# A two-layer decoder step: expert rows handled one by one, with nine row slots and two weight buffers

## The chip, the cores and the metric

The kernel runs on one core of one Trainium2 chip. The metric is the time of one launch on the device, in microseconds (us), lower being better. PE is the matrix engine, VectorE (DVE in the rows) does elementwise work and reductions, ScalarE (ACT) activations, POOL issues the gathers, SP issues most other transfers.

## What is computed

One inference step for 288 tokens of width 1024: 256 prompt tokens (tiles 0 and 1 of 128) and 32 sample tokens (tile 2). There are two layers. Layer 0 mixes with a chunked gated MLP, layer 1 with a short gated convolution; behind each mixer stands a product-key expert layer. All is in float32. Cut to the part that costs most, for one token x of a layer:

```python
q = (rms_norm(x) @ w_query).reshape(HEADS, 2, 128)     # 8 heads
s = einsum('hpd,hpkd->hpk', q, sub_keys)               # 128 keys a side
sv, si = top_k(s, 16)                                  # 16 best of each side
cv, ci = top_k(sv[:, 0, :, None] + sv[:, 1, None, :], 16)
idx = si[:, 0][ci // 16] * 128 + si[:, 1][ci % 16]     # 16 experts a head
g = softmax(cv)
a = gelu(einsum('hkd,d->hk', expert_u[idx], rms_norm(x)))
x = x + einsum('hk,hkd->d', g * a, expert_v[idx])
```

So each token reads 128 expert rows a layer, u and v beside each other, 8 KB in all. A last norm gives the output; the normalised v rows of the sample tokens and the convolution states are outputs too.

## The kernel before

**Items.** An item is one of the 128 picks (head and rank) of a tile: one indirect transfer of 128 rows of 8 KB, 1 MB, into one slot of `uvring`, which has RING = 8 slots. Tile 2 has only 32 tokens and is folded: four heads side by side on the partitions, so it has 32 items. That makes 2 x (128 + 128 + 32) = 576 items, in 288 pairs. POOL (line 552) issues them in order; it waits for the head's indices (`routed`) once per head, and for the release of the slot (item n - RING, by `v_tensor` or `v_vector`).

**What is done with an item.** `dot` (line 1090, VectorE) multiplies the u half with the token and sums, writing the product over the u half. `gelus` (line 833, ScalarE) takes the pair's two sums. `weights` (line 1098, VectorE) multiplies them with the gate and the reciprocal of the softmax's sum. `diagonals` (line 838, ScalarE) scales the identity by that weight, one column per token (for tile 2 the `fold` matrix), and `weigh` on PE (line 582) multiplies the diagonal with the v half, adding in two PSUM banks over the whole tile; its end releases the slot. Some items of tile 0 (ON_VECTOR, 36 in all) are added on VectorE instead, by `add_v` (line 1107), straight onto x.

**Turns.** Each engine's program is a loop over turns p, one pair each. VectorE's turn is: dot(2p), weights(p-1), dot(2p+1), add_v(p-1), then its planned steps. ScalarE's is diagonals(p-1), gelus(p), planned steps. PE's is weigh(2p-2), weigh(2p-1), planned steps. After a tile's last pair `add_sum` (line 1119) adds the sum onto x, at turn END + 2.

**The plan.** `plan_steps` (line 231) lays the dense work (norms, projections, mixers, queries, scores) and the routing (nine parts for two heads, on VectorE, and an exp on ScalarE) into turns when the program is built. Each step has a cost in us, each engine has room per turn (ROOM), a routing part has a turn by which it is due (`due`, line 226), and a step goes no earlier than what it needs. What has to come before the first item stands in `ahead`, turn -1: the whole mixer of layer 0 for tile 0, the first scores and the routing of head 0. `recip` is the last step of a routing.

**Weights.** All dense weights are cut into chunks of 1 MB ([128, 8, 256]). There are four passes (layer 0 tile 0; layer 0 tiles 1 and 2; layer 1 likewise), 112 chunks in all: eight for v, eight for u, eight for out, eight for the queries in each pass of layer 0. They go through `wring` with WRING = 3 buffers. SP's `load_chunk` (line 494) waits until chunk n - WRING has been used (CHUNK_AFTER, by the PE group that used it), PE's `chunk` (line 577) waits for the landing. SP issues in program order: x of tile 0, the identity, chunks 0 to 2, x of tiles 1 and 2, then chunk after chunk, with the other loads hooked behind certain chunks: the four halves of the layer norm's gain and bias behind chunks 5 to 8 (into slots 0 and 1 of `uvring`, as `ln_full`, not yet used by items), eight constants behind chunk 9, eight small loads behind chunk 10, further gains, keys and layer-norm halves later.

```python
for p in range(TURNS):                       # VectorE
    if p < PAIRS:       dot(2 * p)
    if 1 <= p <= PAIRS: weights(p - 1)
    if p < PAIRS:       dot(2 * p + 1)
    if 1 <= p <= PAIRS: add_v(p - 1)
    ...                                      # add_sum at END + 2
    for k in PLAN["DVE"].get(p, []): do(k)
```

## Time and profile before

| | before |
|---|---|
| median of 3 runs | 1852.9 us (1848.88 to 1854.17) |
| the profiled execution | 1849.32 us, of which the span 1847.5 us |
| granted TensorE clock, mean | 0.957 |
| PE, VectorE, ScalarE, POOL busy | 83%, 63%, 22%, 36% of the span |
| bytes moved | 734.98 MB, mean 398 GB/s |
| expert rows (q0), other loads of SP (q1) | 604.02 MB, 127.92 MB |
| items and chunks | 576 gathers, 112 chunk loads |

The profile is of one execution, 3.6 us under the median. Its page has busy shares by engine; a table of forty equal slices of the span with the transfer rate of each; the transfer queues; the chain of work that ended last; and groups of instructions with the mean time of one and what ended the idle time before them. A matmul's own busy time is partly modelled, so a busy PE isn't PE at its peak; and idle time on an engine that isn't the bound costs nothing.

### The profile page before, as it was taken

Reading aid. Unit: us, or ns where it says so; the run is one execution under the profiler, and the core shown is the slowest. Engines: PE = TensorE matmul, PEld = TensorE weight load, DVE = VectorE, ACT = ScalarE, POOL = GpSimd, SP = SyncE. Lnnn points to the kernel's source line nnn. Section 1 sums busy time; section 2 is a strip of 40 time slices with the busy share of each in tenths; the row PEclk is TensorE's granted clock in tenths of the full one; section 3 lists DMA queues with packets and bytes.
Section 4 is the critical chain, followed back from the end, with each engine's and each line's share of the span. In section 5 each row is a group of like instructions: output and inputs, shape, how many; then the busy total and the mean of one; then the engine's idle time right before and its main releaser. Section 6 shows DMA issues by size and latency. Waiting matters only on the chain.

```text
span 1847.5 us, 17661 instructions
## 1 busy us (share of the span) xinstructions
PE 1539.1 (83%) x5880; PEld 864.9 (47%) x5880; DVE 1162.8 (63%) x2913; ACT 412.5 (22%) x1211; POOL 663.3 (36%) x580
## 2 busy tenths in 40 slices
PE   7986998998966998987777699889977777777776
PEld 6884656754832675743232177447533232222211
DVE  1337556766579656668887555666788865555554
ACT  1102231113122312222222121132222321111121
POOL 0003333333334333335444443333444444444442
PEclk9998998998988999999999999989999999999999
DMA  8779999999999999999999999999999999999996
GB/s 322 262 258 394 382 396 389 385 413 408 421 420 404 402 421 421 421 419 415 422 400 402 421 416 421 413 416 421 378 421 412 411 422 421 421 421 421 422 396 285
DMA packets 103821, 734.98 MB, mean 398 GB/s; under 512 B 12369, under 2 KB 12881, under 8 KB 15506
## 3 DMA queue, kind: packets, MB, share of 16 engines
q0 software_dynamic: 82944, 604.02, 79.8%
q1 hardware_dynamic: 20018, 127.92, 17.3%
q10 hardware_dynamic: 768, 1.91, 0.3%
q8 instruction: 47, 0.77, 0.2%
q14 instruction: 44, 0.36, 0.0%
HBM read 732.28 MB, written 1.52 MB: 397 GB/s over the span
## 4 chain that ended last, share of the span: by engine, by line
PE 47%; DMA 36%; DVE 11%; issue 3%; ACT 1%; POOL 1%; DVEq 1%; ACTq 0%; POOLq 0%
DMA uvring<-expert_uv_dram,idx 34%; PE psum L590 26%; PE psum L600 11%; DVE uvring L1094 5%; PE psum L704 4%; PE psum L632 3%; DMA wring<-w_chunks_dram 1%; ACT diag L848 1%; POOL uvring L561 1%; PE psum L608 1%; DMA arena<-ln_bias_dram 1%; PE psum L725 1%; DVE x L1115 1%; PE psum L684 0%; PE psum L687 0%
## 5 line engine op out<-in xcount | busy, mean ns | idle before, releaser
L590 PE MATMUL psum<-uvring,diag 128*128 128x512 f32 (+1 forms) x2160 | 1035.4, 625 | 279.2 <-ACT diag L848 258.0
L561 POOL DMA_INDIRECT uvring<-expert_uv_dram,idx x576 | 663.1, 1151 | 1159.9 <-PE psum L590 949.3
L1094 DVE SCALAR_TENSOR_TENSOR uvring<-uvring,xn 128x1024 f32<-128x1024 f32 x576 | 705.1, 1224 | 515.0 <-DMA uvring<-expert_uv_dram,idx 505.4
L590 PEld LDWEIGHTS psum<-uvring,diag 128*128 128x128 f32 (+1 forms) x2160 | 388.8, 189 | 851.2 <-issue 436.0
L600 PEld LDWEIGHTS psum<-xT,wring 128*128 128x128 f32 x2304 | 295.5, 192 | 31.0 <-issue 26.9
L848 ACT ACTIVATE diag<-ident,wgt 128x128 f32<-128x128 f32 x476 | 166.7, 394 | 616.8 <-DVE wgt L1102 614.7
L600 PE MATMUL psum<-xT,wring 128*128 128x160 f32 (+1 forms) x2304 | 300.6, 289 | 2.0 <-DMA wring<-w_chunks_dram 1.2
L836 ACT ACTIVATE a_gelu<-a_raw 128x2 f32<-128x2 f32 x288 | 58.5, 203 | 404.5 <-DVE uvring L1094 404.3
L755 ACT ACTIVATE arena<-psum 128x128 f32<-128x128 f32 (+2 forms) x164 | 47.9, 304 | 229.3 <-PE psum L600 155.2
L704 PE MATMUL psum<-wring,arena 128*128 128x256 f32 x384 | 86.9, 382 | 0.7 <-issue 0.6
L704 PEld LDWEIGHTS psum<-wring,arena 128*128 128x128 f32 x384 | 72.1, 190 | 17.5 <-issue 8.0
L1102 DVE SCALAR_TENSOR_TENSOR wgt<-a_gelu,erec,gate 128x2 f32<-128x2 f32 x288 | 62.4, 217 | 0.3 <-ACT a_gelu L836 0.3
L632 PE MATMUL psum<-wring,xT 128*128 128x256 f32 x256 | 60.0, 393 | 0.8 <-ACT xT L773 0.8
L632 PEld LDWEIGHTS psum<-wring,xT 128*128 128x128 f32 x256 | 50.0, 197 | 12.1 <-issue 4.8
L1094 DVE DVE_READ_ACCUMULATOR uvring<-uvring,xn 128x1 f32 x576 | 47.0, 82 | 0.0
L1115 DVE SCALAR_TENSOR_TENSOR x<-uvring,wgt,x 128x1024 f32<-128x1024 f32 x36 | 46.0, 1279 | 0.0
L836 ACT ACT_TABLE_LOAD x30 | 38.5, 1283 | 9.6 <-DVE uvring L1094 9.1
L1076 DVE TENSOR_TENSOR x<-x,psum 128x256 f32<-128x256 f32 (+1 forms) x24 | 9.9, 413 | 47.3 <-PE psum L704 47.3
L848 ACT ACTIVATE diag<-fold,wgt 128x32 f32<-128x32 f32 x64 | 17.1, 314 | 76.0 <-DVE wgt L1102 72.4
L1002 DVE BATCH_NORM_STATS2 stats<-arena 128x6 f32<-128x512 f32 (+1 forms) x12 | 7.4, 676 | 35.0 <-ACT arena L755 35.0
L622 PE MATMUL psum<-ident,xn 128*128 128x128 f32 (+1 forms) x96 | 14.5, 304 | 14.9 <-DVE xn L993 14.9
L830 ACT ACT_TABLE_LOAD x19 | 24.4, 1283 | 0.3
(90 smaller groups left out, 626.6 us busy)
## 6 DMA issues: line engine op xcount, KB each, us to landing
wring<-w_chunks_dram SPq DMA_DIRECT2D x112, 1024.0 KB, 9.2
uvring<-expert_uv_dram,idx POOLq DMA_INDIRECT x576, 11.0
gain<-gains_dram SPq DMA_DIRECT2D x4, 512.0 KB, 12.5
x<-x_tok_dram SPq DMA_DIRECT2D x2, 512.0 KB, 8.8
uvring<-ln_gain_dram SPq DMA_DIRECT2D x2, 512.0 KB, 6.8
uvring<-ln_bias_dram SPq DMA_DIRECT2D x2, 512.0 KB, 7.8
keys<-sub_keys_dram SPq DMA_DIRECT2D x2, 512.0 KB, 8.6
keys<-sub_keys_dram SPq DMA_DIRECT2D x1, 1024.0 KB, 6.8
```

Of the source, the lines that this page charges most:

```text
L561: pool.indirect_dma_start(uvring[:, n % RING, :], None, expert_uv, bass.IndirectOffsetOnAxis(ap=idx[t][:, i:i + 1], axis=0),).then_inc(uv_ ...
L590: mm = nc.tensor.matmul(acc[0:r, c * 512:(c + 1) * 512], diag[:, place % DIAGS, 0:r], uvring[:, n % RING, D + c * 512:D + (c + 1) * 512], ...
L600: mm = nc.tensor.matmul(bank(key, WIDTH[n]), w[:, k, j * P:(j + 1) * P], act[:, k, 0:cols], start=(k == 0), stop=(k == KD - 1))
L632: mm = nc.tensor.matmul(bank(k, WCOLS, ROWS[t]), xT[:, kk, LCOL[t]:LCOL[t] + ROWS[t]], w[:, kk, :], start=(kk == 0), stop=(kk == KD - 1))
L704: mm = nc.tensor.matmul(bank(key, WCOLS, ROWS[t]), act[:, h * KD + kk, LCOL[t]:LCOL[t] + ROWS[t]], w[:, kk, :], start=(h == 0 and kk == 0) ...
L755: nc.scalar.activation(out, bank(key, n, rows), func).then_inc(scalar_read, 1)
L830: nc.scalar.activation(gate[t][:, c], gate[t][:, c], ACT.Exp, accum_out=esum[t][:, h:h + 1]).then_inc(exp_done, 1)
L836: nc.scalar.activation(a_gelu[:, c], a_raw[:, c], ACT.Gelu_apprx_tanh).then_inc(gelu_done, 1)
L848: nc.scalar.activation(diag[:, place % DIAGS, 0:32 if t == 2 else P], src, ACT.Copy, scale=wgt[:, c:c + 1]).then_inc(diag_ready, 1)
L1094: nc.vector.scalar_tensor_tensor(out=uvring[:, slot, 0:D], in0=uvring[:, slot, 0:D], scalar=1.0, in1=xn[t][:, :], op0=ALU.mult, op1=ALU.mu ...
L1102: nc.vector.scalar_tensor_tensor(out=wgt[:, c], in0=a_gelu[:, c], scalar=erec[t][:, i // TOPK:i // TOPK + 1], in1=gate[t][:, i:i + 2], op0 ...
L1115: nc.vector.scalar_tensor_tensor(out=x[t][:, :], in0=uvring[:, n % RING, D:2 * D], scalar=wgt[:, c:c + 1], in1=x[t][:, :], op0=ALU.mult, o ...
```

## The change

- RING goes from 8 to 9 slots, WRING from 3 to 2 buffers; the memory is the same.
- Items are handled singly. VectorE's turn becomes dot(2p), weigh(2p-1), dot(2p+1), weigh(2p), then the additions of items 2p-1 and 2p on VectorE, then the plan. ScalarE takes one gelu per item. `weigh` on VectorE makes the diagonal itself, with one tensor_scalar of two scalars (gelu and gate); for an item added on VectorE it makes the weight. The gates are multiplied by the reciprocal of their sum once per routing, in `recip`.
- PE's turn becomes weigh(2p-1), weigh(2p), plan; the first item of a tile waits for the next turn. `add_sum` comes at END + 1.
- The first six chunks go into slots 2 to 7 of `uvring`, the next two into `wring`, all eight issued at once. Behind them SP issues the layer-norm rows whole, the constants, the small loads and x of tiles 1 and 2, all before the first wait for a used chunk.
- The norms of tiles 1 and 2 stand before the first out step in `ahead`, no longer before the first mix step.

```diff
@@ -37,7 +37,7 @@
 WCOLS = 256
-WRING = 3
+WRING = 2
 LAYER_CHUNKS = [
...
@@ -50,9 +50,11 @@
...
 PASS_CHUNK0 = [sum(len(LAYER_CHUNKS[l]) for l, _ in PASSES[:n]) for n in range(len(PASSES) + 1)]
-RING = 8
+EARLY = 6
+RING = 9
 DIAGS = 8
...
@@ -191,7 +193,7 @@
...
     out += [("ACT", ("exp", l, t, i), 1.8, [("route", l, t, i, 5)]),
-            ("DVE", ("recip", l, t, i), 0.2, [("exp", l, t, i)])]
+            ("DVE", ("recip", l, t, i), 0.5, [("exp", l, t, i)])]
     return out
@@ -237,7 +239,7 @@
...
     ahead = first[:cut] + route_steps(0, 0, 0)
-    at = [k for _, k, _, _ in ahead].index(("mix", 0, 0))
+    at = [k for _, k, _, _ in ahead].index(("out", 0, 0, 0, 0))
     ahead[at:at] = norms
...
@@ -248,7 +250,7 @@
...
     for lt, p in END.items():
-        turn["vdone", *lt] = p + 2
+        turn["vdone", *lt] = p + 1
     by = {k: e for e, k, _, _ in ahead + dense + routing}
...
@@ -479,6 +482,9 @@
...
         block = ctx.enter_context(nc.Block())
+        def early_chunk(c):
+            return uvring[:, 2 + c, :].rearrange("p (k c) -> p k c", k=KD)
         def wait_group(e, key):
...
@@ -493,40 +499,38 @@
...
                 l = 0 if n < PASS_CHUNK0[2] else 1
-                of = n - [p for p in PASS_CHUNK0 if p <= n][-1] + LAYER_CHUNK0[l]
-                if n >= WRING:
+                c, r = n - max(p for p in PASS_CHUNK0 if p <= n), n - EARLY
+                if r >= WRING:
                     kind, what = CHUNK_AFTER[n - WRING]
...
                         wait_group(sp, what)
-                sp.dma_start(wring[:, n % WRING, :, :], w_chunks[of]).then_inc(w_landed[n % WRING], 16)
+                sp.dma_start(wring[:, r % WRING, :, :], w_chunks[LAYER_CHUNK0[l] + c]).then_inc(w_landed[r % WRING], 16)
             sp.dma_start(x[0][:, :], x_tok[0:P, :]).then_inc(x_landed[0], 16)
             sp.dma_start(ident[:, :], ident_c).then_inc(ident_landed, 16)
-            for n in range(WRING):
+            for c in range(EARLY):
+                sp.dma_start(early_chunk(c), w_chunks[c]).then_inc(early_landed[c], 16)
+            for n in range(EARLY, EARLY + WRING):
                 load_chunk(n)
+            for row in range(2):
+                sp.dma_start(ln_full[:, row, :], (ln_gain, ln_bias)[row].partition_broadcast(P)).then_inc(ln_landed, 16)
+            sp.wait_ge(brow_zeroed, 1)
+            for dst, src in (
+                (tril[:, :], tril_c), (smask[:, :, :], smask_c), (wsm[:, :, :], w_s),
+                (brow[0:1, :, :], b_s), (iota[:, :], iota_c), (fold[:, :], fold_c),
+                (convw[:, :, :], conv_w), (state[:, :, :, :], conv_state),
+            ):
+                sp.dma_start(dst, src).then_inc(const_landed, 16)
+            for b in range(SB):
+                sp.dma_start(ws2[SS * b:SS * b + SS, :, :], w_s[0:SS, :, 0:SS]).then_inc(ws2_landed, 16)
             for t in (1, 2):
                 sp.dma_start(x[t][0:ROWS[t], :], x_tok[COL[t]:COL[t] + ROWS[t], :]).then_inc(x_landed[t], 16)
-            for n in range(WRING, PASS_CHUNK0[2]):
+            for n in range(EARLY + WRING, PASS_CHUNK0[2]):
                 load_chunk(n)
-                if 5 <= n < 9:
-                    row, half = (n - 5) % 2, slice((n - 5) // 2 * D, (n - 5) // 2 * D + D)
-                    sp.dma_start(ln_full[:, row, half], (ln_gain, ln_bias)[row][:, half].partition_broadcast(P)
-                                 ).then_inc(ln_landed, 16)
-                elif n == 9:
-                    sp.wait_ge(brow_zeroed, 1)
-                    for dst, src in (
-                        (tril[:, :], tril_c), (smask[:, :, :], smask_c), (wsm[:, :, :], w_s),
-                        (brow[0:1, :, :], b_s), (iota[:, :], iota_c), (fold[:, :], fold_c),
-                        (convw[:, :, :], conv_w), (state[:, :, :, :], conv_state),
-                    ):
-                        sp.dma_start(dst, src).then_inc(const_landed, 16)
-                elif n == 10:
-                    for b in range(SB):
-                        sp.dma_start(ws2[SS * b:SS * b + SS, :, :], w_s[0:SS, :, 0:SS]).then_inc(ws2_landed, 16)
-                elif n == 12:
+                if n == 12:
                     sp.dma_start(gain[:, 1, :], gains[1:2, :].partition_broadcast(P)).then_inc(gain_landed[1], 16)
...
@@ -576,8 +580,12 @@
...
                 c += PASS_CHUNK0[n]
-                pe.wait_ge(w_landed[c % WRING], 16 * (c // WRING + 1))
-                return wring[:, c % WRING, :, :]
+                if c < EARLY:
+                    pe.wait_ge(early_landed[c], 16)
+                    return early_chunk(c)
+                r = c - EARLY
+                pe.wait_ge(w_landed[r % WRING], 16 * (r // WRING + 1))
+                return wring[:, r % WRING, :, :]
             def weigh(n):
@@ -736,10 +744,10 @@
...
             for p in range(-1, TURNS):
-                if 1 <= p <= PAIRS:
-                    for n in (2 * p - 2, 2 * p - 1):
-                        if not VEC[n]:
-                            weigh(n)
+                for n in (2 * p - 2, 2 * p - 1, 2 * p):
+                    if 0 <= n < 2 * PAIRS and not VEC[n] and (n in ITEM0.values()) == (n == 2 * p - 2):
+                        weigh(n)
                 for k in PLAN["PE"].get(p, []):
...
@@ -830,35 +838,18 @@
...
                                              ).then_inc(exp_done, 1)
-            def gelus(p):
-                act.wait_ge(dotted, 2 * p + 2)
-                c = slice(2 * p % (2 * TOPK), 2 * p % (2 * TOPK) + 2)
-                nc.scalar.activation(a_gelu[:, c], a_raw[:, c], ACT.Gelu_apprx_tanh).then_inc(gelu_done, 1)
-            def diagonals(p):
-                act.wait_ge(w_ready, p + 1)
-                for n in (2 * p, 2 * p + 1):
-                    if VEC[n]:
-                        continue
-                    t, place, c = ITEMS[n][1], RANK[n], n % (2 * TOPK)
-                    if place >= DIAGS:
-                        act.wait_ge(v_tensor, place - DIAGS + 1)
-                    src = fold[:, :] if t == 2 else ident[:, :]
-                    nc.scalar.activation(diag[:, place % DIAGS, 0:32 if t == 2 else P], src, ACT.Copy,
-                                         scale=wgt[:, c:c + 1]).then_inc(diag_ready, 1)
+            def gelu(n):
+                act.wait_ge(dotted, n + 1)
+                c = n % (2 * TOPK)
+                nc.scalar.activation(a_gelu[:, c:c + 1], a_raw[:, c:c + 1], ACT.Gelu_apprx_tanh).then_inc(gelu_done, 1)
             act.dma_start(gain[:, 0, :], gains[0:1, :].partition_broadcast(P)).then_inc(gain_landed[0], 16)
...
             for p in range(TURNS):
-                if p == 0:
-                    act.wait_ge(ident_landed, 16)
-                    act.wait_ge(const_landed, 16 * N_CONST)
-                if 1 <= p <= PAIRS:
-                    diagonals(p - 1)
                 if p < PAIRS:
-                    gelus(p)
+                    gelu(2 * p)
+                    gelu(2 * p + 1)
                 for k in PLAN["ACT"].get(p, []):
...
@@ -1086,6 +1077,9 @@
...
                     after(did(nc.vector.reciprocal(erec[t][:, i:i + H], esum[t][:, i:i + H])))
+                    g = gate[t][:, i * TOPK:(i + H) * TOPK].rearrange("p (a b) -> p a b", b=TOPK)
+                    after(did(nc.vector.tensor_tensor(g, g, erec[t][:, i:i + H].unsqueeze(2).to_broadcast([P, H, TOPK]),
+                                                      ALU.mult)))
             def dot(n):
...
@@ -1095,26 +1089,31 @@
...
                     op0=ALU.mult, op1=ALU.mult, accum_out=a_raw[:, c:c + 1]).then_inc(dotted, 1)
-            def weights(p):
-                _, t, i = ITEMS[2 * p]
-                c = slice(2 * p % (2 * TOPK), 2 * p % (2 * TOPK) + 2)
-                dve.wait_ge(gelu_done, p + 1)
-                nc.vector.scalar_tensor_tensor(out=wgt[:, c], in0=a_gelu[:, c],
-                                               scalar=erec[t][:, i // TOPK:i // TOPK + 1],
-                                               in1=gate[t][:, i:i + 2], op0=ALU.mult, op1=ALU.mult
-                                               ).then_inc(w_ready, 1)
-            def add_v(p):
-                for n in (2 * p, 2 * p + 1):
-                    if VEC[n]:
-                        _, t, _ = ITEMS[n]
-                        c = n % (2 * TOPK)
-                        dve.wait_ge(w_ready, p + 1)
-                        if RANK[n]:
-                            dve.wait_ge(v_vector, RANK[n])
-                        nc.vector.scalar_tensor_tensor(
-                            out=x[t][:, :], in0=uvring[:, n % RING, D:2 * D], scalar=wgt[:, c:c + 1], in1=x[t][:, :],
-                            op0=ALU.mult, op1=ALU.add).then_inc(v_vector, 1)
+            def weigh(n):
+                _, t, i = ITEMS[n]
+                c = n % (2 * TOPK)
+                dve.wait_ge(gelu_done, n + 1)
+                if not VEC[n]:
+                    place = RANK[n]
+                    if place >= DIAGS:
+                        dve.wait_ge(v_tensor, place - DIAGS + 1)
+                    nc.vector.tensor_scalar(diag[:, place % DIAGS, 0:32 if t == 2 else P],
+                                            fold[:, :] if t == 2 else ident[:, :], a_gelu[:, c:c + 1],
+                                            gate[t][:, i:i + 1], ALU.mult, ALU.mult).then_inc(diag_ready, 1)
+                else:
+                    nc.vector.tensor_tensor(wgt[:, c:c + 1], a_gelu[:, c:c + 1], gate[t][:, i:i + 1], ALU.mult
+                                            ).then_inc(w_ready, 1)
+            def add_v(n):
+                _, t, _ = ITEMS[n]
+                c = n % (2 * TOPK)
+                dve.wait_ge(w_ready, RANK[n] + 1)
+                if RANK[n]:
+                    dve.wait_ge(v_vector, RANK[n])
+                nc.vector.scalar_tensor_tensor(
+                    out=x[t][:, :], in0=uvring[:, n % RING, D:2 * D], scalar=wgt[:, c:c + 1], in1=x[t][:, :],
+                    op0=ALU.mult, op1=ALU.add).then_inc(v_vector, 1)
             def add_sum(l, t):
@@ -1135,23 +1134,26 @@
...
                     weight_prep()
+            dve.wait_ge(ident_landed, 16)
+            dve.wait_ge(const_landed, 16 * N_CONST)
             for p in range(TURNS):
...
                         dve.wait_ge(xn2_spread, (FOLD - 1) * (l + 1))
-                if p < PAIRS:
-                    dot(2 * p)
-                if 1 <= p <= PAIRS:
-                    weights(p - 1)
-                if p < PAIRS:
-                    dot(2 * p + 1)
-                if 1 <= p <= PAIRS:
-                    add_v(p - 1)
+                for n in (2 * p, 2 * p + 1):
+                    if n < 2 * PAIRS:
+                        dot(n)
+                    if 1 <= n <= 2 * PAIRS:
+                        weigh(n - 1)
+                for n in (2 * p - 1, 2 * p):
+                    if 0 <= n < 2 * PAIRS and VEC[n]:
+                        add_v(n)
                 for lt, end in END.items():
-                    if p == end + 2:
+                    if p == end + 1:
                         add_sum(*lt)
...
```

## Rows read from the trace of the kernel before

**Rows 1.** Page, parts 1 to 3: engines, forty slices, row queue
```profile
PE 1539.1 (83%) x5880; PEld 864.9 (47%) x5880; DVE 1162.8 (63%) x2913; ACT 412.5 (22%) x1211; POOL 663.3 (36%) x580
...
GB/s 322 262 258 394 382 396 389 385 413 408 421 420 404 402 421 421 421 419 415 422 400 402 421 416 421 413 416 421 378 421 412 411 422 421 421 421 421 422 396 285
...
q0 software_dynamic: 82944, 604.02, 79.8%
```

**Rows 2.** Windows: busy us and count by engine, PEclk, DMA share, GB/s
```profile
145.00:158.00 13.00, 0.00 (x0) 0.00 (x0) 8.25 (x32) 1.51 (x3) 1.38 (x2) 0.57 1.01 425
158.00:304.00 146.00, 145.56 (x702) 93.17 (x703) 92.14 (x246) 44.14 (x119) 45.78 (x40) 0.98 0.97 390
304.00:313.00 9.00, 1.82 (x6) 1.04 (x5) 5.71 (x8) 1.28 (x5) 0.00 (x0) 0.67 1.01 421
313.00:420.00 107.00, 107.00 (x518) 69.62 (x517) 75.53 (x180) 16.78 (x53) 36.49 (x32) 0.98 0.98 392
```

**Rows 3.** Timeline in the late streaming: start us, us, instruction
```profile
1519.87 1.23 DVE L1094 SCALAR_TENSOR_TENSOR uvring<-uvring,xn 128x1024 f32<-128x1024 f32 x1 [1.25 <-DMA uvring<-expert_uv_dram,idx]
...
1521.72 3.70 PE L590 MATMUL psum<-uvring,diag 128*128 128x512 f32 x8 [1.28 <-ACT diag L848]
...
1523.98 0.94 POOL L561 DMA_INDIRECT uvring<-expert_uv_dram,idx  x1 [2.07 <-PE psum L590]
```

**Rows 4.** Transfers issued from 1400 to 1700 us
```profile
uvring<-expert_uv_dram,idx POOLq DMA_INDIRECT x120, 10.8
```

**Rows 5.** Timeline around a routing block near 550 us
```profile
548.83 0.94 POOL L561 DMA_INDIRECT uvring<-expert_uv_dram,idx  x1 [0.30 <-issue]
...
556.52 1.97 POOL L561 DMA_INDIRECT uvring<-expert_uv_dram,idx  x1 [6.75 <-PE psum L590]
```

**Rows 6.** Groups by line and form, whole run
```profile
L561 POOL DMA_INDIRECT uvring<-expert_uv_dram,idx x576 | 663.1, 1151 | 1159.9 <-PE psum L590 949.3 <-DVE idx L967 135.8 <-DVE x L1115 42.0
...
L848 ACT ACTIVATE diag<-ident,wgt 128x128 f32<-128x128 f32 x476 | 166.7, 394 | 616.8 <-DVE wgt L1102 614.7 <-PE psum L590 1.9
...
L1102 DVE SCALAR_TENSOR_TENSOR wgt<-a_gelu,erec,gate 128x2 f32<-128x2 f32 x288 | 62.4, 217 | 0.3 <-ACT a_gelu L836 0.3
...
L836 ACT ACTIVATE a_gelu<-a_raw 128x2 f32<-128x2 f32 x288 | 58.5, 203 | 404.5 <-DVE uvring L1094 404.3
...
L1057 DVE TENSOR_SCALAR arena<-arena,convw 128x128 f32<-128x128 f32 x16 | 4.0, 293 | 0.0
```

**Rows 7.** Windows again, the 50 us heaviest on VectorE
```profile
550.00:600.00 50.00, 32.16 (x56) 12.56 (x56) 45.88 (x120) 11.46 (x31) 20.95 (x18) 0.83 1.00 407
```

**Rows 8.** Transfers issued from 94 to 135 us, few others in flight
```profile
wring<-w_chunks_dram SPq DMA_DIRECT2D x9, 1024.0 KB, 4.9
```

**Rows 9.** Chain that ended last, its start, in order of time
```profile
59.13 15.11 PE psum L600 x128
...
85.23 10.63 PE psum L704 x48
```

**Rows 10.** Timeline of the mixing, PE behind VectorE
```profile
81.34 0.76 PE L684 MATMUL psum<-brow,ones 128*128 128x256 f32 x2 [1.84 <-DVE arena L1030]
```

**Rows 11.** Timeline of the start of streaming
```profile
136.22 1.07 POOL L561 DMA_INDIRECT uvring<-expert_uv_dram,idx  x1 [135.77 <-DVE idx L967]
...
158.44 6.33 PE L590 MATMUL psum<-uvring,diag 128*128 128x512 f32 x8 [14.12 <-ACT diag L848]
...
162.49 1.83 POOL L561 DMA_INDIRECT uvring<-expert_uv_dram,idx  x1 [15.80 <-PE psum L590]
```

**Rows 12.** Timeline of the end
```profile
1833.50 7.05 PE L590 MATMUL psum<-uvring,diag 128*32 128x512 f32 x16 [1.64 <-ACT diag L848]
...
1834.18 1.22 DVE L1094 SCALAR_TENSOR_TENSOR uvring<-uvring,xn 128x1024 f32<-128x1024 f32 x1 [1.09 <-DMA uvring<-expert_uv_dram,idx]
```

**Rows 13.** Transfers issued from 404 to 408 us, streaming
```profile
wring<-w_chunks_dram SPq DMA_DIRECT2D x1, 1024.0 KB, 9.5
uvring<-expert_uv_dram,idx POOLq DMA_INDIRECT x2, 16.0
```

5 lines of the change are left out of this document (3 added, 2 removed).

## The prediction, made before the changed kernel was run

> **What bounds the kernel now.** I read the page first. PE is busy 83% of the span and VectorE 63%, and the packets of the row queue q0 alone fill 79.8% of the sixteen transfer engines [rows 1]. So I take transfers as the bound and ask where they run below their own best. Best is 421 GB/s: slices 34 to 38 stand at 421 or 422. A slice is 1847.5/40 = 46.19 us, and its loss is 46.19 x (1 - GB/s / 421). By the GB/s row the losses are: slices 1 to 3 (322, 262, 258): 46.2 us; slices 4 to 8 (394 to 385): 17.4 us; slices 9 to 39: 22.8 us in some ten dips, the deepest 378; slice 40: 14.9 us. Together 101.3 us; 1847.5 less that, 1746.2 us, is what the bytes cost at best, and the change moves the same bytes.
>
> Next, windows by engine, to see who holds the transfers back. From 158 to 304 and 313 to 420 us PE is busy throughout, at 390 and 392 GB/s: there PE is the bound. In the gaps before and between, 145 to 158 and 304 to 313, PE does nothing or nearly nothing although rows are at hand [rows 2]. After 420 us transfers lead, and a dip can only be a ring whose slots are all held.
>
> So what holds a slot? In the late streaming the dots come with the data, and a row of 1 MiB costs 1048576 B / 421 GB/s = 2.49 us, a pair 4.98. The pair's weights are made behind the dot that starts at 1519.87, ScalarE makes two diagonals, PE takes both rows from 1521.72 in 3.70 us, and the gather into the first slot starts at 1523.98, into the second half of 3.70 later [rows 3]. Eight slots turn in 8 x 2.49 = 19.9 us, of which a row flies 10.8 us [rows 4] and is held 9.1 us. Where a routing block stands between the second dot of a pair and the next turn's weights, the hold grows: near 550 us POOL, last busy at 548.83 + 0.94, waits 6.75 us for PE [rows 5]. Such blocks are the dips.
>
> **The change, part by part.**
> *Single rows, one more slot.* On VectorE weigh(n) now stands behind dot(n+1), and weigh(2p) ahead of turn p's routing block. A row landing at 0 has dot n+1 over at 2.49 + 1.3, the diagonal at 4.1, PE from 4.35 to 6.15, and the gather behind it at about 6.5 us. Nine slots turn in 22.4 us, so a row can fly 22.4 - 6.5 = 15.9 us: the store of requests grows by 5.1 us. In steady streaming that buys nothing (421 already); the longer flight only replaces waiting. In a dip it covers the block: 6.75 us of wait against 5.1 us more store, and one row of the pair is let go before the block starts. I take two thirds of the 22.8 us, **-15**; bounds 0 (a dip has another cause) and -22.8.
>
> *Diagonals on VectorE.* ScalarE loses 476 x 394 ns and 64 x 314 ns = 184 us, gains 288 more gelus of 203 ns = 58 us. VectorE loses 62.4 us of weights and gains 540 diagonals. The nearest row is a tensor_scalar of the same shape at 293 ns (bounds 217 ns from the weights, 394 ns from ScalarE) [rows 6]: +158 us, with 36 weights for rows on VectorE and 17 products of gates some 10 us: net +105 us, 63% to 69%. Nothing on average. In the heaviest 50 us VectorE is busy 45.88, with 18 gathers [rows 7]; 9 pairs x 0.33 makes it 48.9 of 50. It still fits, so 0, at worst 2 us there. The new wait is weigh(2p) for gelu(2p), with dot(2p+1) of 1.23 us as its cover; if ScalarE is then in an exp with its table loads, dots queue behind it for up to 2 us, which the ring covers. POOL issues are idle 1159.9 us [rows 6], so a longer one costs flight time only. They do lengthen beside VectorE: 0.94 us alone, 1.97 us at 556.52 [rows 5, 6]. [...]
>
> *Two weight buffers.* Chunk n+2 is asked for when n is used, no longer n+3. With little else in flight a chunk lands in 4.9 us [rows 8]; PE takes 15.11 / 4 = 3.78 us for one of the u stage and 10.63 / 3 = 3.54 us in the out stage [rows 9]. With two buffers the pitch is (4.9 + 3.78) / 2 = 4.34 and (4.9 + 3.54) / 2 = 4.22 us: +0.56 x 8 and +0.68 x 6 (two are loaded while PE mixes), together +8.6. This lies on the path to the first gather.
>
> *Six early chunks, constants moved.* SP now issues the eight v chunks at once and then both layer-norm rows, eight constants, eight small loads and x1, x2, before the first wait. 12.5 MB at about 400 GB/s is over by some 34 us, before chunk 8 is asked for (about 38 us), so nothing is behind them. It takes away the short waits of PE for chunks 7 to 12, about 0.3 to 0.7 us each; I count -1.6, since chunk 8 itself is now asked for only when v chunk 6 is used and lands after v ends.
>
> *Norms of tiles 1 and 2 behind the gates.* They now run while PE does the out stage, whose first sum comes after two chunks of 3.54 us. PE no longer waits for them in the mixing, 1.84 us at 81.34, nor runs slower behind that wait [rows 10]: -3 of the 11.0 us between 74.24 and 85.23 [rows 9], bounds -1.8 and -4. Start together: 8.6 - 1.6 - 3 = **+4**; the first gather goes from 136 to about 140.
>
> *Start of streaming and the tile boundary.* PE waits 14.12 us until 158.44 and then takes two rows in 6.33 us; POOL waits 15.80 us until 162.49; the first gather is at 136.22 [rows 11]. Now row 0 goes ahead of turn 0's routing block, at about 151 (before the +4), and row 2 is taken along: some 2.8 us of PE's own bound work leaves the stretch. The idle of 304 to 313 gives one row, 1.7 us, likewise. **-4.5**, bounds 0 and -8.
>
> *The end.* PE starts its last four rows at 1833.50 and takes 7.05 us; the last dot starts at 1834.18 [rows 12]. Singly, the last but one starts at about 1835.9 and all end by 1839.4: **-1.2**.
>
> Sum: +4 - 15 - 4.5 - 1.2 = -16.7. The profiled execution took 1849.32 us (span 1847.5 and 1.8 around it), so 1832.6; the median is 3.6 above it, 1852.9, which gives **1836**.
>
> **Rivals.**
> *Bytes decide, and the dips are not slots (0.17).* The DMA share is 0.97 to 1.00 in the windows [rows 2, 7], which speaks for it; the 6.75 us wait [rows 5] speaks against. Then +4 - 3 - 1.2 = about 0: 1849 to 1855.
> *Two buffers starve PE (0.13), slower.* While PE is the bound, 146 us pass 40 gathers, 7.3 us a pair and about one chunk each. A chunk must be back in 2 x 7.3 - 4.4 = 10.2 us; it lands in 9.5 [rows 13]. It decides above 10.2. Were it 12, a chunk would cost (12 + 4.4) / 2 = 8.2 us, +0.9 on 35 turns of the two stretches, +31, at the start (6 in place of 4.9 us) +8 more: -17 + 39 = +22, about 1875; at 11, 1859. What speaks against: chunks land in 9.5 us while rows beside them take 16.0 [rows 13], so deeper rows do not push them back. [...]
> *More than forecast (0.10).* All dips and both idles vanish: +4 - 22.8 - 8 - 1.2 = -28, 1825.
> The forecast itself has 0.60.
>
> **How the numbers follow.** 0.3%, 5.6 us, is about what a measurement of this kernel can tell from no change. Faster: the forecast and the larger gain, and 0.03 of the first rival: 0.73. Same: 0.14. Slower: 0.13. The range takes the larger gain at its low end, 1822, and at its high end the first rival whole and the mildest of the second: 1856.
>
> **What would show it.** Right: gathers of 1400 to 1700 us land in about 15.9 in place of 10.8 us at the same 421 GB/s; the 378 to 404 slices behind 420 us rise above 412; POOL's wait for PE falls; the first gather near 140. VectorE at 69%, its diagonals near 0.29 us. Wrong: waits of PE for w_chunks in the streaming, chunk landings above 10.2 us, or slices 9 to 39 as they were.

## The result and the profile after

| | before | after |
|---|---|---|
| median of 20 runs each | 1850.0 us | 1855.1 us |
| ratio | | 1.0025 (1.0015 to 1.0035) |
| span of the profiled execution | 1847.5 us | 1849.3 us |
| first gather issued | 136.2 us | 146.0 us |
| first gather to the dot of row 96 | 350.8 us | 343.2 us |
| dot of row 96 to dot of row 575 | 1347.1 us | 1348.0 us |
| last dot to the end | 13.3 us | 12.1 us |

The kernel became 0.25% slower; the forecast was 0.9% faster. I cut the span at the first gather and at the starts of two dots (rows 96 and 575), read from the timeline. So each part of the forecast has its own row: the start +9.8 (forecast +4), the streaming up to row 96 -7.6 (-4.5), everything behind it +0.9 (-15), the end -1.2 (-1.2). ("Row" here and below is an item, one gather of 128 expert rows.) The two profiled executions differ by 1.8 us in their spans, the medians by 5.1, because the profiled execution of after was its fastest, 4.0 us under its median, and that of before 0.7 under.

Parts 1 to 3 of the page of after, the answer to [rows 1]; q8 and q14 are of the kind "instruction" there:

```profile
PE 1562.0 (84%) x5880; PEld 850.6 (46%) x5880; DVE 1268.5 (69%) x3220; ACT 286.5 (15%) x959; POOL 653.3 (35%) x580
...
GB/s 326 218 225 380 421 380 391 393 416 421 421 420 422 402 421 421 420 421 421 421 414 385 421 421 421 421 408 421 419 415 417 408 418 422 421 422 421 413 420 226
...
q0 software_dynamic: 82944, 604.02, 79.2%
...
q8 instruction: 47, 0.77, 0.2%
q14 instruction: 47, 0.39, 0.1%
```

By the forecast's own measure the dips did go: the loss of slices 9 to 39 against 421 GB/s fell from 22.8 to 12.7 us. Slice 40, though, is at 226 in place of 285. Windows over the end of the transfers of after (busy us and count by engine, PEclk, DMA share, GB/s) show what it hides:

```profile
1821.00:1824.00 3.00, 2.42 (x7) 0.55 (x6) 1.46 (x4) 0.20 (x1) 0.14 (x1) 1.00 1.02 423
1824.00:1827.00 3.00, 2.42 (x7) 0.36 (x5) 1.44 (x3) 0.20 (x1) 0.00 (x0) 1.00 0.94 385
1827.00:1830.00 3.00, 1.51 (x4) 0.36 (x4) 1.60 (x4) 0.20 (x1) 0.00 (x0) 1.00 0.14 57
1830.00:1833.00 3.00, 2.44 (x6) 0.36 (x4) 1.99 (x4) 0.21 (x1) 0.00 (x0) 1.00 0.06 25
1833.00:1837.00 4.00, 2.87 (x7) 0.61 (x7) 2.20 (x6) 0.41 (x2) 0.00 (x0) 1.00 0.06 25
```

A share of 0.06 is one engine of sixteen (1/16). Of the last row fifteen parts have landed at 1828.8 us and the sixteenth at 1837.2: one engine works eight microseconds longer, and the last four rows wait for it. In before all sixteen stop together:

```profile
1827.00:1830.00 3.00, 1.77 (x5) 0.49 (x6) 1.59 (x4) 0.53 (x2) 0.00 (x0) 1.00 0.99 410
1830.00:1833.00 3.00, 1.85 (x5) 0.31 (x3) 1.75 (x5) 0.20 (x1) 0.00 (x0) 1.00 0.75 311
1833.00:1836.00 3.00, 2.50 (x6) 0.69 (x7) 1.54 (x4) 0.80 (x4) 0.00 (x0) 1.00 0.02 8
```

In the traces a row's semaphore counts sixteen landings (1152 for the 72 rows of each slot in before), as I read it one part for each transfer engine: while the last part of the last row alone was out, the share stood at 0.06. This is my own reading of these counts in after (us; each line one row's slot, the first of its sixteen parts, the fifteenth, the last):

```
slot       first     15th      last      step of the last
a          1578.03   1580.69   1586.12
b          1580.52   1583.18   1588.62   2.50
c          1583.01   1586.07   1592.04   3.42
d          1585.49   1588.41   1594.55   2.51
e          1587.96   1590.90   1597.03   2.48
```

Fifteen parts are in when the last is 5.4 to 6.1 us away, and the dot waits for all sixteen: those behind a, b and c start 0.02 to 0.03 us after the last part. In before the last comes 0.0 to 1.0 us behind the fifteenth (medians of each 100 us; single rows up to 2.3 us behind row 96), in after 2.8 to 7.6 us from 800 us on. The late engine goes at the pace of the others, 2.48 to 2.51 us a row, and loses 0.93 us in one step. VectorE shows the same step (timeline of after; the released dots):

```profile
1586.14 1.23 DVE L1088 SCALAR_TENSOR_TENSOR uvring<-uvring,xn 128x1024 f32<-128x1024 f32 x1 [0.96 <-DMA uvring<-expert_uv_dram,idx]
...
1588.64 1.22 DVE L1088 SCALAR_TENSOR_TENSOR uvring<-uvring,xn 128x1024 f32<-128x1024 f32 x1 [1.00 <-DMA uvring<-expert_uv_dram,idx]
...
1592.07 1.23 DVE L1088 SCALAR_TENSOR_TENSOR uvring<-uvring,xn 128x1024 f32<-128x1024 f32 x1 [1.93 <-DMA uvring<-expert_uv_dram,idx]
```

Where only rows are read (450 to 544), such a step, of 3.41 to 3.44 us, comes behind rows 477, 509 and 541: once in 32 rows. From row 456 to 536, 16 rows take 39.8 us throughout in before; in after 39.8 or 40.7.

What happens at these steps stands in the same trace. Beside the start of packets of 8 KB on the instruction queue q14, one every 80.5 us, I put the landing of the last part that comes late (my reading of both lists, after, in us):

```
q14 packet starts    1509.5    1590.0    1670.5    1751.0
late landing         1511.59   1592.04   1672.61   1753.03
behind row           445       477       509       541
```

At the start the two weight buffers are seen at once. PE's waits of after, whole run (in before 1.2 us in all stand against w_chunks), and the chain of after in order of time, the answer to [rows 9]:

```profile
PE psum L608 <- DMA wring<-w_chunks_dram: 22.4, 17, 4.2
...
PE psum L712 <- DMA wring<-w_chunks_dram: 6.6, 5, 2.0
```

```profile
43.38 3.85 PE psum L608 x32
47.24 4.92 DMA wring<-w_chunks_dram
52.21 3.85 PE psum L608 x32
...
68.64 7.57 DMA wring<-w_chunks_dram
76.25 3.84 PE psum L608 x32
80.09 0.43 PE psum L692 x2
...
87.68 3.71 PE psum L712 x16
91.40 4.98 DMA wring<-w_chunks_dram
96.42 7.25 PE psum L712 x32
103.69 7.05 DMA wring<-w_chunks_dram
...
146.00 1.08 POOL uvring L565
```

And the new group on VectorE, with the waits of POOL, the answer to [rows 6]:

```profile
L565 POOL DMA_INDIRECT uvring<-expert_uv_dram,idx x576 | 653.1, 1134 | 1167.6 <-PE psum L598 972.0 <-DVE idx L958 145.6 <-issue 37.8
...
L1101 DVE TENSOR_SCALAR diag<-ident,a_gelu,gate 128x128 f32<-128x128 f32 x476 | 163.6, 344 | 52.4 <-ACT a_gelu L844 52.2
```

### The profile page after: what moved, and what is told of

Same layout as the page of the kernel before. It is cut to its first block, busy times and chain, and to the rows that moved or that the text cites. A ratio compares the mean times of both kernels' runs of the same rounds, so it can differ in the third digit from the quotient of the medians.

```text
span 1849.3 us, 17962 instructions
## 1 busy us (share of the span) xinstructions
PE 1562.0 (84%) x5880; PEld 850.6 (46%) x5880; DVE 1268.5 (69%) x3220; ACT 286.5 (15%) x959; POOL 653.3 (35%) x580
## 4 chain that ended last, share of the span: by engine, by line
DMA 45%; PE 40%; DVE 7%; issue 6%; DVEq 2%; POOL 1%; ACT 0%; SPq 0%; POOLq 0%
DMA uvring<-expert_uv_dram,idx 37%; PE psum L598 20%; PE psum L608 11%; DMA wring<-w_chunks_dram 7%; PE psum L712 3%; PE psum L640 3%; DVE diag L1101 1%; DVE uvring L1088 1%; PE psum L616 1%; POOL uvring L565 1%; PE psum L692 1%; PE psum L695 1%; DVE x L1114 0%; DVEq L910 0%; DVE ti L915 0%
## 5 line engine op out<-in xcount | busy, mean ns | idle before, releaser
L598 PE MATMUL psum<-uvring,diag 128*128 128x512 f32 (+1 forms) x2160 | 1053.9, 625 | 233.7 <-DVE diag L1101 225.6
L565 POOL DMA_INDIRECT uvring<-expert_uv_dram,idx x576 | 653.1, 1134 | 1167.6 <-PE psum L598 972.0
L598 PEld LDWEIGHTS psum<-uvring,diag 128*128 128x128 f32 (+1 forms) x2160 | 374.0, 186 | 837.9 <-DVE diag L1101 468.6
L608 PE MATMUL psum<-xT,wring 128*128 128x160 f32 (+1 forms) x2304 | 306.5, 291 | 23.2 <-DMA wring<-w_chunks_dram 22.4
L608 PEld LDWEIGHTS psum<-xT,wring 128*128 128x128 f32 x2304 | 298.6, 194 | 57.7 <-DMA wring<-w_chunks_dram 33.4
L844 ACT ACTIVATE a_gelu<-a_raw 128x1 f32<-128x1 f32 x576 | 114.5, 203 | 1112.3 <-DVE uvring L1088 1107.8
L1101 DVE TENSOR_SCALAR diag<-ident,a_gelu,gate 128x128 f32<-128x128 f32 x476 | 163.6, 344 | 52.4 <-ACT a_gelu L844 52.2
L712 PEld LDWEIGHTS psum<-wring,arena 128*128 128x128 f32 x384 | 71.5, 190 | 26.1 <-DMA wring<-w_chunks_dram 10.3
L640 PE MATMUL psum<-wring,xT 128*128 128x256 f32 x160 | 36.3, 381 | 0.9 <-DMA wring<-w_chunks_dram 0.9
L640 PEld LDWEIGHTS psum<-wring,xT 128*128 128x128 f32 x160 | 30.2, 190 | 8.4 <-issue 3.2
L1021 DVE TENSOR_TENSOR arena<-arena,psum 128x256 f32<-128x256 f32 (+1 forms) x16 | 7.1, 453 | 35.5 <-PE psum L695 35.5
L640 PE MATMUL psum<-uvring,xT 128*128 128x256 f32 x96 | 23.6, 413 | 0.8 <-ACT xT L781 0.8
```

The lines of the kernel that those rows point to most:

```text
L565: pool.indirect_dma_start(uvring[:, n % RING, :], None, expert_uv, bass.IndirectOffsetOnAxis(ap=idx[t][:, i:i + 1], axis=0),).then_inc(uv_ ...
L598: mm = nc.tensor.matmul(acc[0:r, c * 512:(c + 1) * 512], diag[:, place % DIAGS, 0:r], uvring[:, n % RING, D + c * 512:D + (c + 1) * 512], ...
L608: mm = nc.tensor.matmul(bank(key, WIDTH[n]), w[:, k, j * P:(j + 1) * P], act[:, k, 0:cols], start=(k == 0), stop=(k == KD - 1))
L640: mm = nc.tensor.matmul(bank(k, WCOLS, ROWS[t]), xT[:, kk, LCOL[t]:LCOL[t] + ROWS[t]], w[:, kk, :], start=(kk == 0), stop=(kk == KD - 1))
L712: mm = nc.tensor.matmul(bank(key, WCOLS, ROWS[t]), act[:, h * KD + kk, LCOL[t]:LCOL[t] + ROWS[t]], w[:, kk, :], start=(h == 0 and kk == 0) ...
L844: nc.scalar.activation(a_gelu[:, c:c + 1], a_raw[:, c:c + 1], ACT.Gelu_apprx_tanh).then_inc(gelu_done, 1)
```

## The experiments

Each set was timed together with before on one chip, but the sets ran on four chips: e1 to e8 on one, e9 to e11 on the next, then e12, then e13 to e15 (medians of before there 1851.0 and 1851.4, 1851.6, 1849.6, 1853.8 us). Between sets the ratios to before are the fair comparison. "From row 96" is the stretch to the dot of row 575, read from one trace of each kernel.

### Which part of the change costs what

**e1_wide_start** is the changed kernel; only the loading of the first 24 chunks differs:

```diff
-            for c in range(EARLY): ...          # six chunks into slots, then two buffers
+WIDE = 24   # chunks 0 to 23 go round through six slots of uvring and the weight buffers
+        at = n % (EARLY + WRING) if n < WIDE else EARLY + n % WRING
```

> The changed kernel, but chunks 0 to 23 go round through all eight buffers (six row slots and two weight buffers) until the first gather needs the slots, so PE does not wait for a chunk just asked for. Theory A (two weight buffers cost the start): the first gather, at 146.0 us in the changed kernel and 136.2 before, comes at 131 to 133 us (u stage 8 x 3.78, out stage 28.3), and the time falls by about 14 us against the changed kernel, to about 1841 us. Rival B (the start is late because the constants and early loads were moved ahead, not because of the buffers): the first gather stays at 143 us or later and the time at 1852 us or more. If the end is set by the bytes still to move and not by when streaming starts, the first gather comes early and the time still stays above 1850.

Measured: 1838.6 us, ratio 0.993 (0.991 to 0.995). First gather 128.7, row 96 349.6 later, from row 96 1346.9 us. Theory A held, with somewhat more than it said.

**e2_single_r8w3** keeps the change and goes back to the sizes of before:

```diff
-WRING = 2
+WRING = 3
-RING = 9
+RING = 8
```

> The changed kernel with eight row slots and three weight buffers (RING 8, WRING 3), single rows and early chunks kept. Theory A: the start loses its waits for chunks, first gather at about 134 us; the streaming keeps most of what single rows gave, since a row is still let go ahead of the routing block; time about 1844 us. Rival C (the ninth slot is what gained in the streaming): first gather at 134 us but streaming from first gather to last dot as long as before, 1698 us, time about 1850 us.

Measured: 1831.8 us, 0.989 (0.9865 to 0.9914), 12 us less than I expected. First gather 130.0, 345.9 to row 96, from there 1346.4. **e3_pairs_r9w2** makes the two sizes' edit alone on the kernel before (RING = 9, WRING = 2).

> The kernel before with nine row slots and two weight buffers, nothing else changed. Theory A: the v, u and out stages all wait for chunks, 24 chunks at about 0.6 us each, and without the early chunks the first gather comes at about 152 us; streaming gains at most 6 us; time about 1862 us. Rival C (the ninth slot gains as much as single rows do): time at or under 1855 us.

Measured: 1875.6 us, 1.0124 (1.009 to 1.016), the slowest but one, and 14 us more than expected: first gather 159.4, 354.4 to row 96, from there 1344.6. **e4_wide_r8w3** is e1 with RING = 8 and WRING = 3.

> The wide start of the first kernel of this set with eight row slots and three weight buffers. Theory A: same first gather, 131 to 133 us; the difference to the first kernel of this set is what the ninth slot against the third weight buffer is worth in the streaming alone. If the slowest of the sixteen transfer engines limits (a row is let go only when all sixteen parts are in), the ninth slot is worth under 3 us; by the reckoning of the prediction (2.5 us more store of requests) it is worth 5 to 8 us.

Measured: 1829.9 us, 0.989 (0.986 to 0.991). First gather 125.4, 345.5, from row 96 1345.6.

What follows: the sizes cost, the rest gains. After against e2 is 23 us by medians, 16.0 of it at the first gather by the traces (a further 8 is how the two profiled executions lie in their own spreads: e2's 4 us above its median, after's 4 under). e1 against e4, nine slots and two buffers against eight and three with a wide start, is 8.6 us by medians, and in the traces +3.3 at the first gather, +4.1 up to row 96 and +1.3 behind it. And from row 96 on all four lie between 1344.6 and 1346.9 us, with eight slots or nine, two buffers or three, pairs or single rows.

**e5_pairs_wide**: e4's start (24 chunks round nine places, constants early, norms behind the gates) on the kernel before, nothing else.

> The kernel before (pairs of rows, diagonals on ScalarE, eight slots, three weight buffers) with only the start of the wide version: the first 24 weight chunks go round through nine places, the constants early, the norms behind the gates. It is e4_wide_r8w3 with the order of before, so e4 (1829.9 us) less this one is what single rows with diagonals on VectorE bring. Theory 1, from row 96 on the slowest transfer engine sets the pace whatever the order of the rows: first gather at 125 to 126 us as in e4, 350 us more until row 96 (before has 350.8, e4 has 345.5), 1346 to 347 us from row 96 on, 13.3 at the end, together 1839 us, so that single rows bring 5 us in the first 96 rows, 1 us at the end and nothing between. Rival, single rows smooth the dips and are paid back by a cost of the VectorE diagonals: the stretch from row 96 on is then 1346 here too but with its dips and a faster pace where only rows are read, 79.6 us for 32 rows in place of 80.5 us. Second rival, single rows bring nothing and e4 owes all to its start: 1830 us here.

Measured: 1838.7 us, 0.994 (0.992 to 0.996); 125.2, 349.3, 1347.2. The first theory held in time and in every stretch. e4 less e5, single rows with diagonals on VectorE, is -3.8 up to row 96, -1.6 behind it, -1.3 at the end; -8.8 by the medians.

**e11_norms_only**: the kernel before with the norms moved.

```diff
-    at = [k for _, k, _, _ in ahead].index(("mix", 0, 0))
+    at = [k for _, k, _, _ in ahead].index(("out", 0, 0, 0, 0))
```

> The kernel before with one edit: the norms of tiles 1 and 2 planned behind the gates and not ahead of the mixing. Forecast in the prediction: 3 us, bounds 1.8 and 4. Theory: the mixing of 11.0 us falls to 7.6 us as it did in the changed kernel, first gather 133 in place of 136, and 1847 to 1849 us against 1851 of before. Rival: the norms now stand in the way of the routing ahead of the first gather, which gives the gain back: mixing 7.6 us, first gather still at 136, 1850 to 1852 us.

Measured: 1848.2 us, 0.998 (0.9967 to 0.9996), first gather 132.7: -3.5, as expected. e2's 130.0 then leaves -2.7 for the early chunks and constants. How sure such differences are the traces tell too. The start of e4 stands unchanged in nine other traces, and their first gather comes between 125.2 and 129.4 us; the start of after stands in e10 too, with 143.8. And e11, whose program is that of before from row 96 on, took 1353.3 us there, 6.2 more than before, with dips that cost 30.1 us in slices 9 to 39 in place of 22.8. So a first gather is known to about 4 us, and the stretch of the paired kernel with eight slots lies anywhere between 1347.1 and 1353.3.

### How deep a store of requests is worth having

**e6_ahead7** and **e7_ahead6** are e4, asking for fewer rows ahead:

```diff
-                if n >= RING:
-                    m = n - RING
+                if n >= 7:            # e7: 6
+                    m = n - 7
```

> e4_wide_r8w3 with its eight slots, but GpSimd asks for a row when the row seven before it is used up, not eight: one request less in flight, slots and work the same. A row should fly 2.49 us less than in e4 (some 13.5 to 11.0 us). Theory 1, one transfer engine of the sixteen is slower for each row, so that it falls behind the others by as much as the store lets it, and it alone sets the pace: the stretch from row 96 to row 575 stays at 1345 to 1348 us, its last part comes less far behind the fifteenth, and the tail at 0.06 of the transfer share at the end shrinks by some 2.5 us, with no change of the total: 1829 to 1832 us. Rival, a deep store of requests itself makes transfers less efficient (80.5 us per 32 rows against 79.6): then the pace goes back to 79.6 us and the stretch from 96 on loses up to 10 us: 1820 us. Second rival, the dips return in full once the store is smaller: 8 us slower than e4, 1838 us.

> The same with six rows in flight, in eight slots: a row should fly some 8.7 us, less than in the kernel before (10.8 us). Theory 1 (one engine sets the pace as long as it never runs dry): the lag of the last part shrinks again, and since a routing block of 6.75 us still fits in the rest of the store, the stretch from row 96 on grows by 3 to 8 us at most: 1832 to 1838 us. Rival, deep stores cost pace: equal to or faster than e4 by up to 9 us, 1821 to 1830 us. Second rival, the store covers the dips one for one, as the forecast had it (15 us for two slots): 1845 us or more.

Measured: seven ahead 1848.4 us (from row 96 1353.8), six ahead 1893.2 us (1398.1; a row flies 8.6 us). I had expected 1829 to 1832 and 1832 to 1838; the theory that one engine sets the pace whatever the depth fell for both. **e10_after_ahead8** does it to the changed kernel, eight in place of nine.

> The changed kernel (nine slots, two weight buffers), but GpSimd asks for a row when the row eight before it is used up, not nine: the ninth slot's depth alone is undone, memory, start and weight buffers stay. Flight 16.2 to about 13.6 us. Theory: the ninth slot buys nothing, since the slowest transfer engine has work without a break from about row 200 on with eight in flight too; first gather 146, row 96 to 575 at 1348 to 1350 us, 1855 us +- 3, and the tail of the last 10 us of the transfers shorter by 2 us. Rival, the ninth slot is worth what the forecast gave to half of its store: 7 us slower, 1862 us. Second rival, the two weight buffers live off a shallower row ring (chunks come back sooner): 3 us faster or more, mostly between row 0 and row 96.

Measured: 1859.3 us, against before 1.005 (1.0036 to 1.0064), where after has 1.0025; first gather 143.8, 347.2 up to row 96 (after 343.2), from there 1349.3. So from row 96 on the seventh row asked for ahead is worth 44.3 us, the eighth 8.2 (18.5 us in the whole time). The ninth is worth 1.3 there, which is no more than the spread of such traces, and 4.2 in the whole time, between the 0 that I expected and the 7 of the rival. The page of e7, transfer rate by slice:

```profile
GB/s 377 375 194 387 370 402 403 379 421 394 405 376 346 422 421 420 416 386 391 401 395 393 410 422 416 371 383 402 353 376 381 376 395 413 413 422 421 415 400 295
```

Slices at 346, 353 and 371 are what rings that run dry look like, and they are paid for: the loss of slices 9 to 39 is 78.1 us in e7, 28.1 in e6 and 16.5 in e4, and the stretch shrinks with it. The dips are slots, as forecast; but eight rows nearly cover them.

### What the slowest transfer engine does more

**e8_actdiag**: e4 with the diagonals on ScalarE again, row by row; VectorE multiplies gate and gelu of one column.

> e4_wide_r8w3 with the diagonals made by ScalarE again (row by row, behind the gelu of the next row), VectorE makes weights of one column only. VectorE loses some 540 x (344 - 220 ns) = 65 us of busy time, ScalarE gains 540 x 390 ns = 210 us. Theory 1 (the transfer engine decides): no change from row 96 on (1345 to 1348 us), and 0 to 2 us either way before it, 1828 to 1833 us. Rival, the VectorE diagonals cost pace (GpSimd's descriptor writing held up beside them): 32 rows alone take 79.6 us in place of 80.5, the stretch from row 96 on loses 5 to 10 us, 1820 to 1825 us. Second rival, ScalarE's longer chain (a gelu, a hand-over, a 0.39 us diagonal) returns slots later: 3 to 6 us slower, 1833 to 1836 us.

Measured: 1829.2 us, 0.989 (0.987 to 0.991); from row 96 1342.9, with VectorE at 64% in place of 69%. The time is e4's; but the long steps between dots now come at rows 445, 488 and 531, every 43 rows, and the stretch is 2.7 us shorter than e4's, which I had not expected. VectorE had four instructions a row in e4 (dot, reading of its sum, a semaphore wait, diagonal) and has three here: 32 x 4 = 128 and 43 x 3 = 129. An instruction packet, then, and the next two runs ask whose.

**e9_more_instr** (six tiny ScalarE activations per row from row 96 on) and **e12_pe_tiny** (four tiny matmuls for rows 448 to 539):

```diff
+                if n >= 96:                                   # e9, ScalarE
...
+                    for k in range(6):
+                        nc.scalar.activation(spin[:, k:k + 1], ident[:, k:k + 1], ACT.Copy).then_inc(spun, 1)
+                if 448 <= n < 540:                            # e12, PE
+                    for k in range(4):
+                        nc.tensor.matmul(psum[0:32, k:k + 1], fold[:, :], ident[:, 0:1], start=True, stop=True)
```

> e4_wide_r8w3 with six tiny activations of one column (some 0.2 us each) on ScalarE behind the gelu of each row from row 96 on: 2880 instructions on an engine that is 16% busy, and 1.2 us of it in a row of 2.49 us at least, behind the work that anything waits for. In e4 the instruction queues load 47 packets of 16 KB and 47 of 8 KB for 17,962 instructions, so 2880 more should load some 7.5 more of each. Theory: the transfer engine that carries these packets is the one that paces the rows (16 rows take 39.78 us, and 40.7 us where a 16 KB packet falls among them), so the stretch from row 96 to row 575 grows by 7.5 x 0.95 = 7 us, from 1345.6 to about 1353, and the time to 1837 us, although no engine's work stands in the way. Rival: the packets are hidden, since fifteen other engines have room; the stretch stays at 1344 to 1347 us and the time at 1828 to 1832 us.

> e4_wide_r8w3 with four tiny matmuls (32 x 32 weights, one column, into a bank that is no longer used) behind the weighing of each of the rows 448 to 539: 92 x 4 matmuls, at four matmuls and weight loads for every two f32 ones as the records show, some 1470 more PE instructions. In e9 the 2880 ScalarE instructions raised the 8 KB packets from 47 to 69 and left the 16 KB ones at 47, so the 16 KB ones (256 instructions of 64 B) are PE's, and 1470 instructions are 5 to 6 more of them. PE is busy 1.98 us in a row of 2.49 us there, so it keeps its place beside the transfers. Theory: the transfer engine that carries PE's instructions is the slowest of the sixteen and sets the pace with 0.95 us for each packet; the stretch from row 448 to row 544 grows from 244.0 us by 5.4 to 249.4 us, and the time to 1835 us. Rival: as with the 8 KB packets in e9 they are hidden; 244 us and 1830 us.

Measured: e9 1834.2 us (0.990), from row 96 1345.6, the very value of e4; e12 1834.4 us (0.990), rows 448 to 544 in 241.5 us where e4 has 241.6 (the 244.0 of my expectations, here and for e13, was misread; what counts is the difference). Both medians are 4 us over e4's, on other chips and with ratios whose intervals overlap. In the traces 3.1 and 3.2 us of it stand at the first gather, within the spread of that start, and none in the rows that carry the added instructions. The theory that any instruction packet is paid for in time fell twice. The packets did come (part 3 of the page, e9 first, then e12):

```profile
q8 instruction: 47, 0.77, 0.2%
q14 instruction: 69, 0.57, 0.1%
```

```profile
q8 instruction: 52, 0.85, 0.2%
q14 instruction: 47, 0.39, 0.1%
```

In e4 both queues have 47. So e9's 2880 added ScalarE instructions came with 22 more packets on q14 (0.57 MB in 69: 8 KB each), 131 for each, and none on q8. e12's added matmuls and weight loads, 1473 records more (19,435 against 17,962), came with 5 more on q8 (0.85 MB in 52: 16 KB each) and none on q14. The 128 that I reckon with for q14 is what the long steps of e4 and e8 gave (32 x 4, 43 x 3). The 64 B of the expectation of e12 is an estimate: 8 KB over those 128; the bytes of both queues in e4 over its 17,962 records give 65.

Why ScalarE's packets cost nothing can be seen in e9's landings. Seven q14 packets start there between 1500 and 1700 us. Two, at 1569.9 and 1650.4, are 80.5 us apart, 32 rows, as in e4, and I take them for VectorE's. The other five (1506.4, 1551.2, 1599.1, 1643.9 and 1689.6 us) are 44.8 to 47.9 us apart, 18 to 19 rows of seven ScalarE instructions, some 130, and I take them for ScalarE's. Behind each of the five the *fifteenth* part takes one step of 3.15 to 3.32 us in place of 2.48, and the last part none; behind the two (late landings at 1572.0 and 1652.5, steps of 3.40 and 3.45 us) the last part does, and the fifteenth doesn't. So, as I read it, ScalarE's packets delay a transfer engine as well, by 0.7 to 0.8 us each, but another one, which has room: its distance to the last falls from 3.3 to 1.7 us on the way, though VectorE's two packets push the last back in the same time.

**e13_dve_tiny** and **e14_dve_lean** change VectorE's instructions alone, **e15_act_all** moves them to ScalarE:

```diff
+                    for k in range(6):                        # e13, rows 448 to 539
+                        nc.vector.tensor_copy(spin[:, k:k + 1], ident[:, k:k + 1]).then_inc(spun, 1)
...
-                    if place >= DIAGS:                        # e14: implied by the row's landing
-                        dve.wait_ge(v_tensor, place - DIAGS + 1)
...
-            def weigh(n): ...                                 # e15: off VectorE, and on ScalarE:
+                nc.scalar.activation(wgt[:, c:c + 1], a_gelu[:, c:c + 1], ACT.Copy, scale=gate[t][:, i:i + 1] ...
+                    nc.scalar.activation(diag[:, place % DIAGS, ...], ..., ACT.Copy, scale=wgt[:, c:c + 1]) ...
```

> e4_wide_r8w3 with six tiny copies of one column on VectorE ahead of the diagonal of each of the rows 448 to 539: ten VectorE instructions for a row in place of four. 552 more of them are 552 / 128 = 4.3 more 8 KB instruction packets. VectorE is busy 1.65 us in a row of 2.49 us there, so the copies have room. Theory: VectorE's instruction packets go through the slowest transfer engine, and each costs it 0.95 us; the long steps between dots (3.4 us in place of 2.49) come every 12.8 rows in place of every 32, and the stretch from row 448 to row 544 grows from 244.0 us to about 248.1 us; in all 1834 us. Rival, as with ScalarE's and PE's packets in e9 and e12 nothing happens: one long step in 32 rows, 244 us, 1830 us.

> e4_wide_r8w3 without VectorE's wait for the diagonal's place to be free, which is over anyway when the row has landed (its slot was given back by the same matmuls). 532 semaphore instructions fewer, 4198 to 3666, and nothing else. Theory: VectorE's packets fall from 4198 / 128 = 33 to 29; some 3.5 of the four lie behind row 96, so the stretch from row 96 to row 575 falls by 3.3 us, 1345.6 to 1342 us, the long steps come every 43 rows, and the time is 1826 to 1827 us. Rival: no effect, 1345 to 1347 us and 1830 us.

> e4_wide_r8w3 with weights and diagonals on ScalarE, right behind each row's gelu: VectorE keeps two instructions for a row (the dot and the reading of its sum), about 3090 in all in place of 4198, ScalarE gets 540 diagonals of 0.39 us and 576 weights of 0.2 us. The diagonal no longer stands behind the next dot, so a slot is given back some 2 us sooner and a row flies some 15.5 us with eight slots. Theory: 480 x 2 / 128 = 7.5 packets fewer on the slowest engine behind row 96, -7 us, 1345.6 to 1338.5 us, one long step in 64 rows; with the start as it is, 1823 us. Rival 1, the packets are no bound: what stays is the deeper flight, which buys nothing as in the changed kernel: 1346 us and 1830 us. Rival 2, another engine, or ScalarE's packets, is next within 2 us: 1343 us and 1827 us.

| from row 96 | VectorE instructions, all kinds | us | a long step every |
|---|---|---|---|
| e15_act_all | 2291 | 1341.3 | one seen (448 to 544) |
| e14_dve_lean | 2770 | 1344.1 | 43 rows |
| e8_actdiag | 2770 | 1342.9 | 43 rows |
| e4_wide_r8w3 | 3229 | 1345.6 | 32 rows |
| e13_dve_tiny | 3781 | 1352.1 | 12 to 13 rows (448 to 540) |

The instructions are my count of the records, semaphore waits included. One trace of a kind is good to 1 or 2 us here: e1, e2, e9 and e12 have the 3229 of e4 and take 1345.6 to 1346.9, after and e10 with theirs 1348.0 and 1349.3. So the small differences of the table, e14's 1.5 us above all, prove little by themselves (e14 was expected at 1342, e15 at 1338.5). The sharpest reading is inside e13. The long steps stand behind rows 460, 473, 485, 498, 511, 524 and 537, seven in place of e4's three, and rows 448 to 544 take 245.1 us in place of 241.6: 3.6 us for four steps, 4.1 expected. Over the whole table it is 10.8 us for 1490 instructions, 0.93 us for each 128.

That these steps go with instruction packets can be read off directly. Rows 446 to 545 of eight traces (after, e4, e8, e9, e12 to e15) have 24 steps of the last landing above 3 us, and ahead of each of the 24, by 2.05 to 2.38 us, a q14 packet starts: in e13 at 1530.6, 1563.9, 1594.7, 1627.9, 1661.1, 1694.2 and 1727.2 us, with the late landings at 1532.7, 1566.0, 1596.7, 1630.0, 1663.1, 1696.3 and 1729.5. In before no last landing of these rows is late; the packet at 1623.1 us lengthens one step of the fifteenth part, to 3.47 us, and that costs nothing, as in e9.

Medians: e13 1838.1, e14 1828.8 (0.986), **e15 1819.4 us, 0.9815 (0.9801 to 0.9828)**, the best kernel of the study, 1.9% faster than before and 2.1% than the change by the ratios. Its page:

```profile
PE 1555.1 (85%) x5880; PEld 848.8 (47%) x5880; DVE 1128.3 (62%) x2644; ACT 663.0 (36%) x2075; POOL 651.0 (36%) x580
...
GB/s 378 403 114 422 390 395 414 420 420 421 412 420 421 421 421 422 420 421 421 415 422 404 421 419 421 411 420 421 392 421 420 411 422 422 422 421 422 421 401 263
```

Part of e15's gain isn't packets: up to row 96 it takes 338.9 us where e4 takes 345.5, since a slot comes back sooner (a row flies 15.5 us late in the run, with eight slots, e4 13.6).

## Why the prediction was wrong

**The step that failed** is "In a dip it covers the block ... I take two thirds of the 22.8 us, -15". It measured +0.9, and the other terms of the sum come to -1.7 us. The ninth slot, on which the step builds, gave 1.3 us behind row 96 (e10 to after), within the spread of the traces. Two things stood behind it.

First, the loss in the GB/s row is a mean over sixteen engines, and a slot returns when the last of them is in. A fall of the mean is a loss of time only if the slowest engine stops too. In before the slowest engine is about 1 us behind at most by the medians, and so, as I read it, it stops in a dip like the others. Deeper in flight, fifteen engines ran ahead and the sixteenth kept its lag. The 10.1 us that slices 9 to 39 gained bought no time: slice 40 lost 6.5 us more, in the tail of one engine, and slices 1 to 3 8.0 more, at the start.

Second, I counted the diagonals on VectorE as busy time ("0, at worst 2 us"), and not as instructions. From row 96 on VectorE has 2519 records before and 3229 after. 458 of the 710 more are semaphore waits (65 before, 523 after), which the busy counts don't show. 710 / 128 = 5.5 packets at 0.95 us (a long step of 3.44 us less the usual 2.49) are 5.3 us, if all of them fall on a time when their engine is the last. The runs split it more directly, from row 96 on: single rows with the diagonals left on ScalarE gain 4.3 us (e5 1347.2, e8 1342.9), the diagonals and their waits on VectorE take 2.7 back (e8 to e4, 1345.6), and nine slots with two buffers 1.3 more (e1). Of these only the first is clear of the 1 or 2 us of a trace, and e5's kind is the less steady one. What the dips of before really cost is an estimate: by the table's slope the slowest engine would allow its 2519 instructions some 1342 us, and it took 1347.1, so 5 us and not 22.8; in e11's trace, with the same instructions, it would be 11. The forecast had no term for the packets and none for the lag of one engine, and took the mean rate for the time.

The late transfer engine isn't slow all along: between two long steps the last part moves on by 2.48 to 2.51 us like all the others, and where only rows are read it falls back only behind q14 packets, at the pace of VectorE's instructions. No run here shows which engine it is by number.

**The start**, +4 forecast, +9.8 measured. *Norms*: -3 said, -3.5 measured in e11. *Early chunks*: -1.6 said, -2.7, which is inside the 4 us to which a first gather is known. *Two weight buffers*: "+8.6" said, +16.0 measured between e2 (130.0) and after (146.0). That is +6.7 in the u stage (36.7 us against 30.0; 4.5 said), +7.2 in the out stage (35.5 against 28.3; 4.1 said), and +2.2 on the first u chunk. The pitch was right for a chunk that lands in 4.9 us. But each stage has one chunk that lands late, in 7.57 and 7.05 us, behind loads of 512 KB that SP issued just before it (keys at 60.0 and 65.1 us, layer-norm rows at 100.5 and 101.0), and with two buffers nothing covers that. In e2, with three, one chunk of the u stage took 8.20 us, and the stage still ran at 3.75 us a chunk.

**Start of streaming and tile boundary**, -4.5 said. Single rows alone bring -3.8 (e5 to e4) and -4.9 (before to e2); the further 2.7 of after come together with its later first gather. That PE, the bound there, has done more of its work by then is my argument; no run shows it apart.

**The end**, -1.2: measured -1.2. **The flight**, 15.9 us said, 16.1 measured (median of the rows asked for from 1400 to 1700 us); **VectorE** at 69% as said, though its diagonal took 344 ns and not 293 (inside the bounds, 217 to 394). ScalarE's 184 us is the busy time of its diagonals, 166.7 + 17.1; the product that the forecast writes beside it would be 208.

**The rivals.** *Bytes decide, and the dips are not slots* gave the right time, 1849 to 1855, for a wrong reason: e7 shows that dips are slots. That the measured 1855.1 lies inside the forecast's range, at its end, is luck in the same sense: the range reached there for the sake of these two rivals. *Two buffers starve PE* was off in the streaming, and right in kind at the start. Behind 135 us PE waited 14.6 us on L608. Four chunk landings of 9.5 to 10.3 us do stand on the chain that ended last, from 1075 to 1153 us, about the 10.2 us at which the rival said it would decide; but rows 288 to 336, which are handled there, took 159.7 us against 160.4 before, so the price was nothing that one can see. GpSimd's issues were no slower for the diagonals (1134 ns against 1151), and in e8, with them gone from VectorE, the time is e4's; so nothing here speaks for issues held up by the diagonals (an issue takes 1103 ns in e8 and 1131 in e4). Issues do take longer beside VectorE's work as a whole: in before the 72 with none of it over them took 0.94 us in the mean, the other 504 1.18 us, by my count; the 0.94 us at 548.83, which the forecast calls alone, ran beside MAX8 instructions of VectorE. e14, which has the diagonals on VectorE and as many VectorE instructions as e8, takes 1344.1 us from row 96 against e8's 1342.9: no more than the spread.

The steps add up to +9.8 - 7.6 + 0.9 - 1.2 = +1.9 us, the difference of the spans but for rounding; the medians differ by 5.1. The profiled execution of after was its fastest; where the other 3 us are, the one trace can't tell. The 3.6 us that the forecast added to get from the profiled execution of before to its median came from three runs; with twenty it is 0.7, so the same sum would have said 1833.

**Open**: why behind a packet of 0.33 us (8 KB by q14, median of after) the last part's step is 0.95 us longer; why it is 0.93 us behind VectorE's packets, and 0.7 to 0.8 on the fifteenth part behind ScalarE's; what moves a first gather by 4 us from one execution to the next; and how much of the dips of before is loss, since its own traces differ by 6 us.

## What to carry to other kernels

A transfer rate is a mean; before pricing its dips, look at the spread of a row's sixteen landings and at the end of the transfers, where a share of 0.06 is one engine at work. Where the transfers bound the stream, as here at 421 GB/s, count the instructions of every engine as well, semaphore waits too: e14's 532 waits fewer took four packets off q14 (47 to 43), and over the kernels of the table 128 more instructions on VectorE went with 0.93 us. What counts is the part of a row that lands last; here each of its 24 late steps stood behind a q14 packet, at the pace of VectorE's instructions, and ScalarE's and PE's packets brought none (e9, e12). And price the buffer that is given up by its slowest load, not by the usual one.

## What the hardware showed that I hadn't expected

- Instruction packets come while the kernel runs: after has 17,962 instruction records and, within its span, 47 packets of 16 KB on q8 and 47 of 8 KB on q14. 128 more VectorE instructions cost the stream 0.93 us; 2880 ScalarE (22 packets) and some 1470 PE instructions (5 packets) cost it nothing, though behind ScalarE's the fifteenth part of a row came 0.7 to 0.8 us late (e9).
- The last part of a row came 2.8 to 7.6 us behind the other fifteen for a whole millisecond (after, medians of 100 us), and the mean share still read 1.01 (after, 1500 to 1700 us).
- The ring's worth was steep and then flat: 44.3 and 8.2 us for the seventh and eighth row asked for ahead (e7, e6, e4), and 1.3, no more than the spread, for the ninth (e10).
- A diagonal of 128 x 128 with two column scalars took VectorE 344 ns (after); ScalarE 394 (before) to 402 ns (e15) with one.
